# Value tile last in the input projection, keys prepared per unit, modulation tiles two at a time

**Profiler page.** How to read it: one execution, slowest core, us unless ns; L and a number is a source line. 1 busy time by engine, 2 the same in 40 slices (tenths; PEclk the granted TensorE clock), 3 DMA queues, 4 the chain that set the end, 5 groups by cost and what they waited for, 6 DMA issues and landing times.

```text
span 1728.3 us, 27180 instructions
## 1 busy us (share of the span) xinstructions
PE 1611.4 (93%) x10297; PEld 1473.3 (85%) x10297; DVE 1148.0 (66%) x1645; ACT 673.8 (39%) x903; POOL 243.6 (14%) x256
## 2 busy tenths in 40 slices
PE   6899899889999999999989899888899999999996
PEld 2899755789999999999989666786899999999996
DVE  5876467876456566656766456536587777778885
ACT  3312345224221222122233354235455565565563
POOL 0000101330000000000400211322110011011020
PEclk9899899899999999999989899898999999999998
DMA  9543000232334444444321000115675686677594
GB/s 371 177 151 110 28 0 1 78 118 104 115 110 157 147 146 146 146 146 146 124 74 49 28 0 1 49 73 189 240 257 203 236 262 214 234 231 255 203 341 150
DMA packets 45150, 251.04 MB, mean 145 GB/s; under 512 B 5612, under 2 KB 6396, under 8 KB 23200
## 3 DMA queue, kind: packets, MB, share of 16 engines
q1 hardware_dynamic: 28160, 192.16, 30.8%
q0 software_dynamic: 16352, 57.76, 10.9%
q10 hardware_dynamic: 576, 0.26, 0.1%
HBM read 237.01 MB, written 13.22 MB: 145 GB/s over the span
## 4 chain that ended last, share of the span: by engine, by line
PE 76%; DVE 9%; issue 5%; ACT 4%; POOL 2%; DMA 2%; SPq 1%; DVEq 0%; ACTq 0%; POOLq 0%
PE pp L700 43%; PE pp L1117 8%; PE popr L928 4%; PE pp L1118 3%; PE pm L700 3%; PE pp L882 2%; PE popr L700 1%; PE pp L1038 1%; DMA mod_first<-in_wsh 1%; DVE w_lo L1832 1%; PE pp L1121 1%; ACT w_hi L1410 1%; DVE tmpA L1601 1%; DVE h_lo L1613 1%; PE pm L908 1%
## 5 line engine op out<-in xcount | busy, mean ns | idle before, releaser
L700 PE MATMUL pp<-h_hi,w_hi 128*128 128x320 f32 x1152 | 271.3, 317 | 18.4 <-DVE h_lo L1613 10.8
L700 PE MATMUL pp<-h_lo,w_hi 128*128 128x320 f32 x1152 | 266.2, 313 | 0.0
L700 PE MATMUL pp<-h_hi,w_lo 128*128 128x320 f32 x1152 | 266.0, 313 | 0.0
L1117 PE MATMUL pp<-g_hl,w_hi 128*128 128x384 f32 x784 | 234.0, 361 | 7.4 <-DVE tmpA L2030 5.2
L700 PEld LDWEIGHTS pp<-h_hi,w_hi 128*128 128x128 f32 x1152 | 196.1, 191 | 24.7 <-issue 21.9
L1832 DVE TENSOR_TENSOR w_lo<-raw,w_hi 128x2048 fp32r<-128x2048 f32 x81 | 185.2, 2287 | 35.1 <-ACT w_hi L1410 34.9
L1118 PE MATMUL pp<-g_hl,w_lo 128*128 128x192 f32 x784 | 198.6, 253 | 0.0
L700 PEld LDWEIGHTS pp<-h_hi,w_lo 128*128 128x128 f32 x1152 | 196.4, 191 | 0.0
L700 PEld LDWEIGHTS pp<-h_lo,w_hi 128*128 128x128 f32 x1152 | 196.2, 191 | 0.0
L1538 DVE TENSOR_TENSOR w_lo<-raw,w_hi 128x2048 fp32r<-128x2048 f32 x56 | 128.3, 2292 | 100.4 <-ACT w_hi L1183 100.4
L1183 ACT ACTIVATE w_hi<-raw 128x2048 fp32r<-128x2048 f32 x56 | 107.0, 1910 | 205.4 <-PE pp L700 205.3
(11 more groups left out here) (305 smaller groups left out, 3194.5 us busy)
## 6 DMA issues: line engine op xcount, KB each, us to landing
raw<-in_ws SPq DMA_DIRECT2D x137, 1024.0 KB, 4.8
modraw<-in_wmod POOLq DMA_DIRECT2D x80, 512.0 KB, 3.6
scond<-in_ws SPq DMA_DIRECT2D x27, 1024.0 KB, 5.2
mod_first<-in_wmod SPq DMA_DIRECT2D x4, 1024.0 KB, 16.3
out_y<-tok SPq DMA_DIRECT2D x7, 512.0 KB, 4.9
mod_first<-in_wsh SPq DMA_DIRECT2D x3, 1024.0 KB, 12.1
xT<-in_xT SPq DMA_DIRECT2D x2, 1280.0 KB, 18.9
token_rows<-tok SPq DMA_DIRECT2D x5, 512.0 KB, 3.0
```

What stands on the lines that cost most here:

```text
L700: ins = mm(out[:, at_bank(lo, hi)], x, y[:, lo:hi], start=f, stop=end)
L1117: ins = mm(out, w_hi[c % 3][a], both, start=kt == 0, stop=False)
```

**Old kernel.**

| | us |
|---|---|
| median of 3 runs (1730.06 to 1733.05) | 1731.17 |
| the profiled execution | 1730.03 |
| its span | 1728.3 |
| TensorE matmul busy | 1611.4 (93%) |
| VectorE busy | 1148.0 (66%) |
| ScalarE busy | 673.8 (39%) |
| GpSimd busy | 243.6 (14%) |

**Task.**

```python
sh1, sc1, g1, sh2, sc2, g2 = modulation(cond, w_mod[l], b_mod[l])
h = rms_norm(x, norm1[l]) * (1.0 + sc1) + sh1
z = h @ w_in
bg, cg, xa, q, k, v = jnp.split(z, EVEN_SPLITS, axis=-1)       # even layer; the odd layer has q, k, v, xd
u = jnp.pad(cg * xa, ((0, 0), (1, 1), (0, 0)))
ya = bg * (u[:, :-2] * conv_w[0] + u[:, 1:-1] * conv_w[1] + u[:, 2:] * conv_w[2])
qh, kh, vh = qkv_heads(q, k, v, q_gain, k_gain, rope)          # rms_norm of q and k, rotary turn
o = blocked_attention(qh, jnp.concatenate([kc, kh], axis=2), jnp.concatenate([vc, vh], axis=2))
y = jnp.concatenate([ya, merge_heads(o)], axis=-1) @ w_out
x = x + g1 * y
```

**Patch.** The slabs hold q0 q1, k q2, q3 v. The fifth norm tile's sums and spreading are hooked into the last slab, whose second tile is the value; VectorE copies that tile. Ahead of the first unit's maxima stand only the first head's key split and its constants; the second head's split follows those maxima on VectorE, and the value transposition stands between the second and the third of them. In layer 0 the conv steps handle two modulation tiles each in place of 3, 2 and 3, and four tiles move between the query slabs' steps. In layer 1 the pooling remainders are placed ahead of the weight split and between the norms.

```diff
-            return T_IN[l] + 2 * S_QKV[l] + (0, 1, 2, 4, 5)[n]
+            return T_IN[l] + 2 * S_QKV[l] + n
...
                     alone(G.tensor_copy(keysA[g][rows, 0:PAST], kc))
+                    alone(G.tensor_tensor(keysA[g][others, 0:PAST], kc, keysA[g][rows, 0:PAST].bitcast(F32), ALU.subtract))
+                    if g == 0:
+                        if l == 1:
+                            alone(G.tensor_copy(masks_r[:, 0], mx("mprev")))
+                            alone(G.tensor_copy(masks_r[:, 1], mx("mnext")))
+                        G.tensor_copy(ident_r[:], ident).then_inc(cached_ready, 1)
                     alone(G.tensor_copy(keysB[g][0:HD, 0:PAST], kc))
-                    alone(G.tensor_tensor(keysA[g][others, 0:PAST], kc, keysA[g][rows, 0:PAST].bitcast(F32), ALU.subtract))
...
-                alone(G.tensor_copy(masks_r[:, 0], mx("mprev")))
-                alone(G.tensor_copy(masks_r[:, 1], mx("mnext")))
-                G.tensor_copy(ident_r[:], ident).then_inc(cached_ready, 1)
...
-                         {(1, 0): (sums, 3), (1, 1): (spread_out, 3)})
+                         {(0, 0): (sums, 3), (0, 1): (spread_out, 3), (1, 0): (sums, 4), (1, 1): (spread_out, 4)})
...
-            def qk_norm(l):
-                taken(pe, T_IN[l] + 2 * S_QKV[l] + 3)
+            def turn_values(l):
+                taken(pe, T_IN[l] + 2 * S_QKV[l] + 5)
                 use_pm(M_V[l])
                 for t in range(TT):
                     last = nc.tensor.transpose(pm[:, t * P:(t + 1) * P], v[:, t * P:(t + 1) * P], ident)
                 last.then_inc(pm_done, 1)
-                sums(l, 4)
-                spread_out(l, 4)
...
                 pe.wait_ge(cached_ready, l + 1)
-                pe.wait_ge(keys_ready, 2 * l + 2)
-                pe.wait_ge(rotated, 5 * l + 5)
-                pe.wait_ge(pm_free, M_V[l] + 1)
+                pe.wait_ge(k_hi_done, 2 * l + 1)
+                pe.wait_ge(keys_ready, 2 * l + 1)
...
                 for b in range(4):
+                    if b == 2:
+                        turn_values(l)
                     max_scores(0, b, 0)
+                pe.wait_ge(rotated, 5 * l + 5)
                 turn_max(0, 0)
+                pe.wait_ge(pm_free, M_V[l] + 1)
+                pe.wait_ge(key_rows_in, l + 1)
+                pe.wait_ge(k_hi_done, 2 * l + 2)
+                pe.wait_ge(keys_ready, 2 * l + 2)
+                pe.wait_ge(out_kept, (UNITS + 2) * l + 2)
                 units(pe, unit)
...
-                key_copies(0)
-                square_root(l, 4)
-                key_copies(1).then_inc(keys_ready, 1)
+                key_hi(0)
+                q_hi(l, 0, 0)
+                key_hi(1)
+                for g in range(2):
+                    last = A(keysB[g][0:HD, PAST:KEYS], k[unit_rows(g)[0]], ACT.Copy)
+                last.then_inc(key_rows_in, 1)
...
-                m = MOD_FIRST + 8 * n
+                m = MOD_FIRST + 6 * n
                 lo(s + 1)
-                mods(m, 3, prod=dump_in)
+                mods(m, 2, prod=dump_in)
                 lo(s + 2)
-                mods(m + 3, 2, prod=dump_in)
+                mods(m + 2, 2, prod=dump_in)
...
                 lo(s + 3)
-                mods(m + 5, 3, prod=dump_in)
+                mods(m + 4, 2, prod=dump_in)
...
                     lo(s + 1)
+                    mods(MOD_FIRST + 12, 2, prod=dump_in)
                     rotate(l, 0)
                     lo(s + 2)
-                    for n in (1, 2):
+                    rotate(l, 1)
+                    mods(MOD_FIRST + 14, 2, prod=dump_in)
+                    rotate(l, 2)
+                    lo(s + 3)
+                    for n in (3, 4):
                         rotate(l, n)
-                    lo(s + 3)
-                    rotate(l, 3)
...
                 pool_tile(3)
+                pool_lo(2)
+                rotate(l, 3)
+                pool_lo(3)
                 lo(s + 3)
-                pool_lo(2)
-                pool_lo(3)
-                rotate(l, 3)
+                rotate(l, 4)
...
             def qk_norm(l):
-                rotate(l, 4)
-                for g in range(2):
-                    rows, others = unit_rows(g)
-                    dve.wait_ge(k_hi_done, 2 * l + g + 1)
-                    last = V.tensor_tensor(keysA[g][others, PAST:KEYS], k[rows], keysA[g][rows, PAST:KEYS].bitcast(F32), ALU.subtract)
-                last.then_inc(keys_ready, 1)
+                t = T_ATT[l] - 1
+                dve.wait_ge(tile_done, t + 1)
+                V.tensor_copy(two(v[:]), banks(pp[t % 2])).then_inc(tile_free[t % 2], 1)
+                key_lo(l, 0)
...
-                for u in range(3):
+                prepare(0, 0)
+                key_lo(l, 1)
+                for u in (1, 2):
                     prepare(u, 0)
...
-        qs = slabs(w[:, q0 + heads])
-        return [qs[0:1], slabs(w[:, q0 + 512:q0 + 768]), qs[1:2]]
+        qs, kv = w[:, q0 + heads], w[:, q0 + 512:q0 + 768]
+        return [slabs(np.concatenate([qs[:, 0:2 * P], kv[:, 0:P], qs[:, 2 * P:], kv[:, P:]], axis=1))]
```

More of the change, by code:

```diff
@@ L315, in build @@
         gap_ready, gap_exp, mask_ready, routed = (sem(n) for n in ("gap_ready", "gap_exp", "mask_ready", "routed"))
+        key_rows_in = sem("key_rows_in")
         eps_set = sem("eps_set")
@@ L1159, in _ @@
             project_in(0)
-            qk_norm(0)
             attention(0)
@@ L1166, in _ @@
             project_in(1)
-            qk_norm(1)
             attention(1)
@@ L1267, in project_in @@
                 square_root(l, 2)
-                copy_tile(t + 3, v[:])
-                hi(s + 3)
+                keep_norm_tile(l, 3)
                 if l == 1:
                     pool_hi_part(2)
-                keep_norm_tile(l, 3)
+                hi(s + 3)
+                square_root(l, 3)
                 if l == 1:
                     pool_hi_part(3)
-                square_root(l, 3)
                 keep_norm_tile(l, 4)
+                square_root(l, 4)
             def keep_norm_tile(l, n):
@@ L1298, in qk_norm, with key_hi @@
                 act.wait_ge(rotated, 5 * l + 3)
-                def key_copies(g):
+                def key_hi(g):
                     rows, _ = unit_rows(g)
                     A(keysA[g][rows, PAST:KEYS], k[rows], ACT.Copy).then_inc(k_hi_done, 1)
-                    return A(keysB[g][0:HD, PAST:KEYS], k[rows], ACT.Copy)
-                key_copies(0)
-                square_root(l, 4)
-                key_copies(1).then_inc(keys_ready, 1)
+                key_hi(0)
[4 more added lines that the diff above has]
+                last.then_inc(key_rows_in, 1)
                 act.wait_ge(pm_done, M_V[l] + 1)
@@ L1315, in qk_norm, with q_hi @@
                 act.dma_start(newk_d[l], k[:, LAT:TOK]).then_inc(kv_out, 16)
+                taken(act, T_IN[l] + 2 * S_QKV[l] + 5)
                 act.dma_start(newv_d[l], v[:, LAT:TOK]).then_inc(kv_out, 16)
+            def q_hi(l, u, i):
+                for half_rows in (slice(0, HD), slice(HD, P)):
+                    A(blocks(qA[u % 2][half_rows]), unit_q(u, i), ACT.Copy).then_inc(q_hi_done, 1)
             def attention(l):
-                def q_hi(u, i):
-                    for half_rows in (slice(0, HD), slice(HD, P)):
-                        A(blocks(qA[u % 2][half_rows]), unit_q(u, i), ACT.Copy).then_inc(q_hi_done, 1)
                 def max_row(u, i):
@@ L1349, in unit @@
                         if nu is not None and k == 0:
-                            q_hi(nu, i)
+                            q_hi(l, nu, i)
                     if nu is not None:
@@ L1357, in unit @@
                     A(att_out(u), po, ACT.Copy).then_inc(po_free, 1)
-                q_hi(0, 0)
                 max_row(0, 0)
@@ L1718, in rotate, with key_lo @@
                 V.tensor_tensor(z[:, LAT:TOK], z[:, LAT:TOK], prow[:, P:2 * P], ALU.mult).then_inc(rotated, 1)
-            def qk_norm(l):
-                rotate(l, 4)
-                for g in range(2):
-                    rows, others = unit_rows(g)
-                    dve.wait_ge(k_hi_done, 2 * l + g + 1)
-                    last = V.tensor_tensor(keysA[g][others, PAST:KEYS], k[rows], keysA[g][rows, PAST:KEYS].bitcast(F32), ALU.subtract)
-                last.then_inc(keys_ready, 1)
+            def key_lo(l, g):
+                rows, others = unit_rows(g)
+                dve.wait_ge(k_hi_done, 2 * l + g + 1)
+                V.tensor_tensor(keysA[g][others, PAST:KEYS], k[rows], keysA[g][rows, PAST:KEYS].bitcast(F32), ALU.subtract
+                                ).then_inc(keys_ready, 1)
+            def qk_norm(l):
+                t = T_ATT[l] - 1
+                dve.wait_ge(tile_done, t + 1)
+                V.tensor_copy(two(v[:]), banks(pp[t % 2])).then_inc(tile_free[t % 2], 1)
+                key_lo(l, 0)
             def attention(l):
```

**Estimate beforehand.** TensorE, busy 93% of the span, was taken to set the time, so its waits counted: 6.3 + 3.1 + 3.2 + 1.3 = 13.9 us, from 1731.2 to 1717 us, range 1711 to 1723, mostly for TensorE's clock at the attention openings.

**After the run.** New time over old: 0.9882, so faster.

The changed kernel took 1712.8 us (median of 4 runs, 1708.3 to 1714.7) beside 1732.1 us for the kernel before: ratio 0.9882, 95% interval 0.9861 to 0.9903, which is 17 to 24 us. The profiled execution, 1708.3 us with a span of 1706.5, is the fastest of the four, so its span exaggerates the gain (21.8 us against 19.3 in the medians).

The account below looks back on a forecast made before the run.

Parts of the forecast that it names:

- its sum of 13.9 us: Whole kernel: 6.3 + 3.1 + 3.2 + 1.3 us saved, from 1731.2 to 1717 us.
- Two waits in the first projection: TensorE's waits before the third and seventh slabs, 3.2 and 3.1 us, should both go: 6.3 us.
- the emptying instruction: First projection: VectorE's instruction emptying TensorE's PSUM pair, queued behind two or three modulation tiles; two at a time, several microseconds earlier.
- Four modulation tiles beside the query slabs: Moved to where VectorE waits for norm sums anyway; no TensorE wait expected from them.
- The slower outcome that the forecast named: First projection's waits return at norm spreadings, first scores come no earlier after the last slab: about 1735 us; slower 0.03.
- Layer 0's opening, 3.1 us net: From norm spreading after layer 0's last slab to first maxima: 10.45 - 2.7 - 4.2 - 0.5, about 3.1 us gained.
- forecast 10.45 - 4.2: Layer 0's opening: 10.45 us before; about 4.2 left for spreading, two products, value copy and one key subtraction.
- forecast 2.7: Layer 0: the fifth norm tile's sums, rotation and spreading move ahead into the slab, about 2.7 us.
- The second head's key split, put at 0.5 us: Layer 0: the second key subtraction, behind the first unit's maxima, costs about 0.5 us.
- Layer 1's opening and pooling product: Layer 1: opening held by GpSimd's identity gains 3.2 us; the 1.3 us pooling-product wait goes, its step preceding the weight split.
- GpSimd: named in passing: Attention openings: GpSimd has the identity ready earlier, no longer preparing both key groups first; no separate size given.

**Why the prediction was right in kind and short in size.**

The forecast was 1717 us, within 1711 to 1723; measured were 1712.8 us. It named the direction and the places; its sum of 13.9 us was short of the 17.3 us that the stretches it spoke of gave, and of 19.3 us in the medians.

The main cause: TensorE waits less for the engines that prepare its work, at two kinds of places. In the first projection, two modulation tiles in place of three between VectorE's steps let VectorE empty the PSUM pairs in time, and two waits of 3.2 and 3.1 us are gone. This part alone took the kernel from 1732.3 to 1719.9 us, and undoing it alone in the changed kernel gave 1725.5. At the two attention openings (from a layer's last slab product to its first maxima), the fifth norm tile ahead of the value tile and GpSimd's identity ahead of its other preparations let the maxima start 4.6 and 4.4 us after that product instead of 10.8 and 11.1; TensorE still waits 3.0 and 2.8 us there, for VectorE's key split. This part is worth the other 6.8 us.

- **Two waits in the first projection, put at 6.3 us: the mis-sized term.** Both went, but from the first product to the first norm spreading TensorE took 9.0 us less (111.64 to 102.65). The forecast priced a wait by its length. Behind the wait of 3.2 us the clock read 0.50 for some 3.4 us while TensorE was working again, which cost 1.7 us more: the four slabs from there took 58.2 us for 384 products, where the changed kernel ran 399 in the same time. Most of the last 1.0 us is a slower clock at the projection's start (0.78 and 0.83), which the change does not touch. The forecast left the clock out of this term and named it for the attention openings only.
- **Why VectorE came late: half of it seen.** The forecast had the emptying instruction queued behind two or three modulation tiles. It was, but VectorE also stood waiting for the loads of those tiles, 7.4 us in all in the kernel before and 0.7 us in the changed one. Ahead of the first wait about 2.5 us of the 4.3 us gained are one tile less and 1.9 us a shorter wait for its load. No run separates the two.
- **Four modulation tiles beside the query slabs: no wait expected, none came.** With them there, TensorE is busy for all of the 40.2 us between the first norm spreading and the last slab product. The slower outcome that the forecast named, waits that come back at the spreadings, did not come.
- **Layer 0's opening, 3.1 us net: right.** From the last slab product to the first maxima 6.2 us less (forecast 10.45 - 4.2), for 3.1 us more in the slabs (forecast 2.7). The second head's key split, put at 0.5 us behind the maxima, cost nothing there: with both splits put ahead of the maxima the opening was 0.86 us longer and the time from the first maxima to the first value product the same 8.78 us, since ScalarE's table load of 1.28 us ends last. Something else takes its place: at the same clock of 0.50 that time was 8.40 us in the kernel before, 0.4 us less. The value transposition was moved there and takes TensorE 1.3 us; no run tests it alone.
- **Layer 1's opening and pooling product, put at 3.2 and 1.3 us: about right.** The opening is 6.7 us shorter; the slabs are 1.5 us longer although the pooling wait of 1.3 us is gone from them; net 5.2 us. At the same clock of 0.50 the time from the first maxima to the first value product grew by 1.0 us (10.94 to 11.93, read with the modulation tiles undone), which leaves 4.2 us against 4.5.
- **GpSimd: named in passing, and it decides.** The forecast said that the identity would be ready earlier too, and put no price on it. With GpSimd's old order put back alone, the changed kernel took 1726.9 us, 14.1 more, and waited over 8 us for the identity in each layer. With GpSimd's new order alone, the kernel before took 1727.7 us, 3.7 less: then the late fifth norm tile and the key splits behind it hold the maxima. The two belong together; either without the other leaves most of the wait.

What stays open: 2 us between the 17.3 us in the stretches and the 19.3 us of the medians (3.4 us when the time from first maxima to first value product is compared at one clock, which leaves 15.9 us in the stretches; the interval is 17 to 24 us), and why the modulation tiles alone gave 12.4 us by the medians where their stretch shows 9.0. Stretches that the change does not touch differ by 2 to 4 us from execution to execution, with the granted clock.

**What to carry to other kernels.**

Filler work between the steps that empty TensorE's buffers should be cut to what the engine finishes before the next buffer is due, its own waits for loads included; the same filler costs nothing where that engine waits for a long chain anyway. When several engines prepare one start, list what each still has to do after the last common event: the gain comes only when the slowest list is cut, and cutting any other first can even cost time. A wait of a few microseconds in TensorE should be priced with the slow stretch that can follow it: here 0 to 3 us on top of waits of 2.9 to 4.2 us.

**What the runs showed of the hardware.**

A wait of TensorE of about 3 to 4 us was followed by a slow stretch in some cases and not in others. In the kernel before, idle from 76.8 to 80.0 us, the clock read 0.88 from 80 to 82, 0.50 from 82 to 84 and 0.77 from 84 to 86: it fell some 1.5 us after TensorE had resumed. In the two other runs that kept this wait it had fallen before TensorE resumed: with the modulation tiles undone (idle 4.2 us, until 80.7) and with GpSimd's order alone (idle 4.1 us, until 80.3). In the latter it stayed down longest; some 6.0 us at 0.50 behind the wait cost 3.0 us (an estimate from the clock of 0.61 from 80.28 to 88.00 us). The second wait of that projection, 2.9 to 3.1 us, was followed by a fall only with the tiles undone; in the kernel before and with GpSimd's order alone the clock stayed at 1.00 to 157 us. In order: the tiles undone, first and second wait; GpSimd's order alone, first wait, during it and behind it.

```profile
80.00:80.70 0.70, 0.00 (x1) 0.04 (x1) 0.70 (x2) 0.00 (x0) 0.34 (x1) 0.83 0.90 357
142.00:144.00 2.00, 2.00 (x8) 2.00 (x9) 1.89 (x4) 0.61 (x1) 0.00 (x0) 0.50 0.00 0
...
79.00:80.28 1.28, 0.00 (x0) 0.03 (x1) 1.28 (x4) 0.00 (x0) 0.31 (x1) 0.70 0.86 314
80.28:88.00 7.72, 7.72 (x34) 7.72 (x35) 7.53 (x10) 0.00 (x0) 0.75 (x2) 0.61 0.78 268
```

From first maxima to first value product in layer 0, the same instructions ran at 0.71 in the changed kernel's profile and at 0.50 in the changed kernel with the modulation tiles undone, with both key splits first, and with GpSimd's old order, though their openings took 4.6, 5.4 and 10.0 us.
